# mLSTM output gates: the sum of logarithms and the product with z from VectorE to GpSimd, the norm's weight into h's product

## Chip, cores and metric

One core of a Trainium2 chip runs the whole program. The metric is the device time of one execution in microseconds; the median of several runs is compared.

## What is computed

One layer of an encoder, 1024 rows by 1024 channels, all float32: a pre-norm, one wide input projection, an mLSTM branch of 4 heads in both directions, a differential attention branch of 8 heads, a gated merge, an output projection, a post-norm. The change touches only the output gate of the mLSTM branch:

```python
h = h2[:B] + jnp.flip(h2[B:], 2)                      # both directions
h = _rmsnorm(h.transpose(0, 2, 1, 3), m_norm_g.reshape(M_HEADS, M_V_DIM))
h_a = jax.nn.sigmoid(m_o) * h.reshape(B, S, M_WIDTH) * jax.nn.silu(m_z)
```

## The kernel before

The program is written by hand: each engine has its own instruction list, and semaphores order them. The heads of the mLSTM run one after the other, heads 0 to 2 in a loop, head 3 written out (`last`).

**Projection tiles.** The input projection runs in tiles of 128 output columns by all 1024 rows, eight tiles to a head (0: o, 1: z of the first 128 channels; 2: o, 3: z of the second 128; 4 and 5: q and k of the next head; 6 and 7: v of the next head). Each float32 weight tile is held as a high and a low part, so a half tile (512 rows) is 24 matmuls of 128x512. A tile's life: SP loads it (`load_weights`, two buffers); ScalarE writes the high part (`split_high`, L1599), which it issues right after it has read the second half of the tile two before; GpSimd writes the low part in four pieces of 128x256 (`split_weights`, L590); TensorE multiplies (`proj_half`, L696), half 0 into PSUM bank 0, half 1 into bank 1, each only when ScalarE has read the half before it in that bank (`read_half`, L1606).

**A head on TensorE** (`m_head`, L856). Steps t = 0 to 7 each pair a half tile with the small products of two chunks (one per direction, `m_products`). Then come tile 4's second half, tile 5's first, the first round of transposes of h (`h_rounds`, L785, behind the norm's `hs_done`), tile 5's second half, the second h round, tiles 6 and 7 with the transposes of v and k between.

**The gate.** A head has two parts e = 0, 1 of 128 channels. With a = sigmoid(o) and silu(z) = z * sigmoid(z), the kernel forms sigmoid(o) * sigmoid(z) = exp(-(ln(1+exp(-o)) + ln(1+exp(-z)))). VectorE clamps (`gate_clamp`, L1219), ScalarE takes exp and ln of each (`gate_exp_ln`, L1614, L1616), VectorE adds the two (`gate_sum`, L1224), ScalarE takes the exponential (`gate_exp`, L1739), VectorE multiplies z by the norm's weight `hg` and by that (`gate_final`, L1229), and `h_out` (L1331) multiplies the transposed h in PSUM by the result. For e = 0 the sum is in step 5 and the product in step 6 (`m_step`, L1235); for e = 1 both stand behind the norm's scaling (L1385), ahead of `h_out(h, 0)` and of the next head's convolution taps (`conv_taps`, L1118: per channel group one tensor_scalar, three products with addition, one clamp, all 128x1024). The sums, logarithms and the convolution's second group share the buffer `ab` (sigmoid_work).

**ScalarE's order at a head's end** (`m_head`, L1831): the norm's squares, ln and exp (L1842 to L1848); exp and ln of z for e = 1; read of tile 4's second half and high split of tile 6; `gate_exp(h, 1)`; read of tile 5's first half; the stores of h; read of tile 5's second half and high split of tile 7; reads of v, the convolution's sigmoids.

**GpSimd's order** (L624 to L648): the low splits of tiles 0 to 7, then the masks of the next head's decay arguments (`w_arguments`, L633, eight pieces), head after head. In the last head, rotation of the first attention query (`rope`) follows the splits, and VectorE does shuffles and the first key's rotation (`rope_first_k`) instead of taps.

Of the kernel before, what the change touches and what calls it, by code (L numbers as in the profile page):

```python
# [14 lines left out]
HALF = 512  # L15
MH, MQK, MV = 4, 128, 256
# [16 lines left out]
G_M = 8  # L33
# [10 lines left out]
ALU = mybir.AluOpType  # L44
# [6 lines left out]
QUARTER = 2 * P  # L51
QUARTERS = D // QUARTER
# [43 lines left out]
def is_zero(h):  # L96

    return isinstance(h, int) and h == 0
# [21 lines left out]
def hybrid_block(nc, x, pre_norm_g, w_in, conv_w, conv_b, gate_b, m_norm_g, lambda_qk, a_norm_g,  # L120
                 w_branch_m, w_branch_a, b_merge, w_out, post_norm_g, consts, out):
    ctx = ExitStack()
    with ctx:
# [6 lines left out]
        def signal(name, per_head=1, base=0):  # L130
            return Signal(sem(name), per_head, base)
# [200 lines left out]
        state_done = signal("state_done", 7)  # L332
        chi_done = signal("chi_done", 7)
        clo_done = signal("clo_done", 7)
        gate_dve = signal("gate_dve", 8)
        gate_act = signal("gate_act", 10)
        conv_dve = signal("conv_dve", 12)
        conv_act = signal("conv_act", 6)
# [234 lines left out]
        def _(pool):  # L573
# [53 lines left out]
            def w_arguments(h):  # L627
# [5 lines left out]
                        w = pool.tensor_tensor(at, masks_f[:, r].unsqueeze(1).to_broadcast([P, 2, P]), at, ALU.subtract)  # L633
                w.then_inc(w_arg_set, 1)

            w_arguments(0)
            with pool.Fori(0, MH - 1) as h:
                for j in range(8):
                    split_weights(G_M, 8, h, j)
                w_arguments(h + 1)  # L640
            for j in range(4):
                split_weights(G_M, 8, MH - 1, j)
            for j in range(4, 8):
                split_weights(G_M, 8, MH - 1, j)
            pool.wait_ge(rope_loaded, 16 * 2)
            rope(0, 0)
            pool.wait_ge(rope_done, 3 * 1 + 3)
# [377 lines left out]
        def _(dve):  # L1025
# [92 lines left out]
            def conv_taps(hn, j):  # L1118

                n = 5 * j  # L1120
                g, _ = tile_no(0, 0, 0, j) if is_zero(hn) else tile_no(G_M, 8, hn - 1, 4 + j)
                src, y = conv_in[j], conv_sum(hn, j)
                if j == 1:
                    dve.wait_ge(pads_set, hn + 1)
                dve.wait_ge(proj_read, 2 * g + 2)
                dve.tensor_scalar(y, src[:, 0:S], hcv[:, j, 0:1], hcv[:, j, CONV:CONV + 1],
                                  ALU.mult, ALU.add).then_inc(conv_dve.sem, 1)
                for w in range(1, CONV):
                    dve.wait_ge(conv_dve.sem, conv_dve.after(hn, n + w - 1))
                    dve.scalar_tensor_tensor(y, src[:, w:w + S], hcv[:, j, w:w + 1], y,  # L1130
                                             ALU.mult, ALU.add).then_inc(conv_dve.sem, 1)
                dve.wait_ge(conv_dve.sem, conv_dve.after(hn, n + CONV - 1))
                dve.tensor_scalar(qkf[:, j], y, -1.0, LARGEST, ALU.mult, ALU.min).then_inc(conv_dve.sem, 1)
# [78 lines left out]
            def gate_clamp(h, e, part):  # L1212

                g, _ = tile_no(G_M, 8, h, 2 * e + part)
                dve.wait_ge(proj_read, 2 * g + 2)
                src = rawb[:] if part == 0 else zg[:, e]
                if part == 0 and e == 1:
                    dve.wait_ge(gate_dve.sem, gate_dve.after(h, 2))
                dve.tensor_scalar(ab[:, part], src, -1.0, LARGEST, ALU.mult, ALU.min).then_inc(gate_dve.sem, 1)  # L1219

            def gate_sum(h, e):

                dve.wait_ge(gate_act.sem, gate_act.after(h, 5 * e + 3))
                dve.tensor_tensor(ab[:, 1], ab[:, 0], ab[:, 1], ALU.add).then_inc(gate_dve.sem, 1)  # L1224

            def gate_final(h, e):

                dve.wait_ge(gate_act.sem, gate_act.after(h, 5 * e + 4))
                dve.scalar_tensor_tensor(zg[:, e], zg[:, e], hg[:, e:e + 1], ab[:, 1], ALU.mult,  # L1229
                                         ALU.mult).then_inc(gate_dve.sem, 1)  # L1230

            def chunk(r, t):
                return t if r == 0 else NC - 1 - t
# [1 line left out]
            def m_step(h, t):  # L1235
# [20 lines left out]
                if t == 2:  # L1256
                    gate_clamp(h, 0, 0)
                elif t == 4:
                    gate_clamp(h, 0, 1)
                elif t == 5:  # L1260
                    gate_sum(h, 0)
                elif t == 6:
                    gate_final(h, 0)
                    gate_clamp(h, 1, 0)

                if t > 0:
# [57 lines left out]
            def h_out(h, e):  # L1324


                for k in (2 * e, 2 * e + 1):
                    i = k % 2
                    dve.wait_ge(tr_done.sem, tr_done.after(h, k))
                    dve.wait_ge(spilled_m[i], 16 * (2 * h + (e + 1)))  # L1330
                    dve.tensor_tensor(hst[:, i], ps[:, (7, 2)[i], :], zg[:, e, i * HALF:(i + 1) * HALF],  # L1331
                                      ALU.mult).then_inc(tr_read.sem, 1)

            def shuffle(hh, n):

# [35 lines left out]
            def m_head(h, last):  # L1371
# [12 lines left out]
                for c in range(NC):  # L1384
                    d = dve.tensor_scalar(hacc[:, c], hacc[:, c], hstat[:, 1, c:c + 1], None, ALU.mult)  # L1385
                d.then_inc(hs_done.sem, 1)
                gate_sum(h, 1)
                gate_final(h, 1)
                h_out(h, 0)
                if not last:  # L1390
                    conv_taps(h + 1, 0)
# [198 lines left out]
        def _(act):  # L1590
# [140 lines left out]
                return t if r == 0 else NC - 1 - t  # L1731

            def gate_exp_ln(h, e, part):
                act.wait_ge(gate_dve.sem, gate_dve.after(h, 4 * e + part))
                exp_ln(ab[:, part], gate_act.sem, gate_act.after(h, 5 * e + 2 * part))

            def gate_exp(h, e):
                act.wait_ge(gate_dve.sem, gate_dve.after(h, 4 * e + 2))
                act.activation(ab[:, 1], ab[:, 1], ACT.Exp, scale=-1.0).then_inc(gate_act.sem, 1)  # L1739

            def read_oz(h, n):
# [356 lines left out]
```

## Time and profile before

| | us |
|---|---|
| median of 3 runs | 1660.07 (1657.18 to 1660.17) |
| profiled execution | 1660.44, of which the span 1658.4 |
| the four mLSTM heads | about 133 to 600 of the span, some 117 each |
| busy: TensorE, VectorE, ScalarE, GpSimd | 1600.7, 985.6, 831.5, 542.7 |

A row of a timeline is a run of like instructions of one engine: its start, how long it lasts, engine, source line, operation, what it writes and reads, the count, and in brackets how long the engine was idle before it and on whom it waited. PE is TensorE, DVE VectorE, ACT ScalarE, POOL GpSimd.

### The profile page before, as it was taken

How to read it: one execution, taken by the hardware profiler on the slowest of the kernel's cores; microseconds unless marked ns; L12 is line 12 of the kernel's file. 1: busy time of each engine (PE TensorE's matmuls, PEld its weight loads, DVE VectorE, ACT ScalarE, POOL GpSimd, SP SyncE). 2: the span in 40 equal slices, each digit the busy share in tenths (PEclk: the TensorE clock that was granted, in tenths of full speed). 3: DMA queues.
4: the chain of work that ended last, by engine and by line, in shares of the span. 5: the costliest groups of instructions: out<-in, count | busy, mean ns of one | idle time of the engine just before them, and what ended most of it. 6: DMA issues, size and time to landing. Idle time of an engine off the chain costs nothing.

```text
span 1658.4 us, 23808 instructions
## 1 busy us (share of the span) xinstructions
PE 1600.7 (97%) x8311; PEld 1338.9 (81%) x8311; DVE 985.6 (59%) x1607; ACT 831.5 (50%) x1474; POOL 542.7 (33%) x589
## 2 busy tenths in 40 slices
PE   6999999999999999999999999999999998999998
PEld 5788888888888878787777778787878887888898
DVE  6803774765665667777777777777776112334313
ACT  5314654654655654646464646555555234555312
POOL 4242152252161255151414233333310333333560
PEclk8999999999999999999999999999999999999999
DMA  5131021121121231212121212111211535432432
GB/s 164 34 121 39 26 88 39 55 72 38 51 74 29 66 87 29 58 32 58 32 57 32 57 32 57 32 44 32 53 60 32 181 114 165 152 92 86 127 102 102
DMA packets 130138, 116.08 MB, mean 70 GB/s; under 512 B 5210, under 2 KB 116379, under 8 KB 129060
## 3 DMA queue, kind: packets, MB, share of 16 engines
q1 hardware_dynamic: 125476, 102.78, 21.8%
q10 hardware_dynamic: 4608, 12.58, 2.0%
q8 instruction: 33, 0.54, 0.1%
q14 instruction: 21, 0.17, 0.0%
HBM read 85.96 MB, written 21.00 MB: 64 GB/s over the span
## 4 chain that ended last, share of the span: by engine, by line
PE 70%; DVE 10%; ACT 9%; issue 8%; DMA 2%; DVEq 0%; ACTq 0%; SPq 0%
PE ps L696 50%; PE ps L704 6%; PE ps L1002 6%; PE ps L908 2%; PE ps L900 2%; ACT aT_split L1903 2%; DVE aT_split L1437 2%; DMA k_stack<-k_stack 2%; DVE negmax L1432 2%; ACT probs L1898 1%; PE ps L785 1%; DVE state_f L1293 1%; ACT num L1801 1%; ACT w_split L1599 1%; PE ps L723 1%
## 5 line engine op out<-in xcount | busy, mean ns | idle before, releaser
L696 PE MATMUL ps<-xn_split,w_split 128*128 128x512 f32 x4224 | 1012.0, 396 | 0.4 <-DVE gate_cols L1198 0.4
L696 PEld LDWEIGHTS ps<-xn_split,w_split 128*128 128x128 f32 x4224 | 788.3, 189 | 166.6 <-DVE gate_cols L1198 0.6
L590 POOL TENSOR_TENSOR w_split<-w_raw,w_split 128x256 fp32r<-128x256 f32 x384 | 327.7, 884 | 956.9 <-ACT w_split L1599 956.3
L1898 ACT ACTIVATE probs<-ps,negmax 128x1024 f32<-128x1024 f32 x128 | 143.0, 1117 | 129.6 <-DVE negmax L1432 129.6
L1432 DVE TENSOR_REDUCE negmax<-ps 128x1 f32<-128x1024 f32 x128 | 150.0, 1212 | 2.4 <-PE ps L900 2.4
L1437 DVE TENSOR_TENSOR aT_split<-ps,aT_split 128x512 fp32r<-128x512 f32 x128 | 88.4, 691 | 100.8 <-ACT aT_split L1903 99.9
L900 PE MATMUL ps<-k_stack,q_stack 128*128 128x512 f32 x512 | 133.7, 403 | 2.8 <-DMA k_stack<-k_stack 2.7
L900 PEld LDWEIGHTS ps<-k_stack,q_stack 128*128 128x128 f32 x512 | 91.4, 188 | 20.9 <-issue 3.3
L704 PEld LDWEIGHTS ps<-aT_split,va_split 128*128 128x128 f32 x768 | 95.1, 190 | 10.6 <-issue 7.1
L704 PE MATMUL ps<-aT_split,va_split 128*128 128x256 f32 x768 | 98.8, 285 | 2.5 <-DVE aT_split L1437 1.9
L1599 ACT ACTIVATE w_split<-w_raw 128x1024 fp32r<-128x1024 f32 x94 | 98.9, 1052 | 0.2
L908 PEld LDWEIGHTS ps<-ident,mix 128*128 128x128 f32 x512 | 57.4, 140 | 49.0 <-DVE aT_split L1437 33.5
L908 PE MATMUL ps<-ident,mix 128*128 128x128 f32 x512 | 80.5, 280 | 16.2 <-DVE aT_split L1437 13.4
L696 PE MATMUL ps<-h_split,w_split 128*128 128x512 f32 x384 | 90.1, 398 | 4.6 <-DVE h_split L1507 4.6
L1002 PEld LDWEIGHTS ps<-wo_split,h_split 128*128 128x128 f32 x768 | 92.3, 192 | 0.1
L1002 PE MATMUL ps<-wo_split,h_split 128*128 128x256 f32 x768 | 92.3, 283 | 0.0
L696 PEld LDWEIGHTS ps<-h_split,w_split 128*128 128x128 f32 x384 | 73.5, 192 | 21.3 <-issue 5.1
L1426 DVE SCALAR_TENSOR_TENSOR mix<-probs,rden,mix 128x1024 f32<-128x1024 f32 x64 | 82.2, 1285 | 2.3
L1606 ACT ACTIVATE v_f<-ps 128x512 f32<-128x512 f32 x56 | 33.4, 597 | 97.3 <-PE ps L696 97.0
L1903 ACT ACTIVATE aT_split<-ps 128x512 fp32r<-128x512 f32 x128 | 75.8, 592 | 7.8 <-PE ps L908 6.2
L601 POOL TENSOR_TENSOR qk_f<-qk_f,w_argument 128x512 f32<-128x512 f32 x30 | 39.5, 1317 | 75.5 <-DVE raw_b L1345 37.8
L1507 DVE TENSOR_TENSOR h_split<-h_split 128x1024 fp32r<-128x1024 f32 x8 | 13.1, 1642 | 77.2 <-ACT h_split L1989 77.2
(247 smaller groups left out, 1773.8 us busy)
## 6 DMA issues: line engine op xcount, KB each, us to landing
w_raw<-in_w_in SPq DMA_DIRECT2D x80, 512.0 KB, 3.9
k_stack<-k_stack SPq DMA_DIRECT2D x16, 512.0 KB, 4.2
qk_f<-spill_g SPq DMA_DIRECT2D x16, 512.0 KB, 3.6
spill_g<-qk_f ACTq DMA_DIRECT2D x12, 512.0 KB, 2.6
w_argument<-m_rows SPq DMA_DIRECT2D x8, 512.0 KB, 5.3
spill_m<-hT_f ACTq DMA_DIRECT2D x16, 256.0 KB, 2.2
spill_a<-o_out SPq DMA_DIRECT2D x32, 128.0 KB, 1.8
h_split<-spill_m SPq DMA_DIRECT2D x8, 512.0 KB, 5.0
```

The source lines that it names most:

```text
L590: lo = pool.tensor_tensor(wsp[b][:, 1, ks_], raw[b][:, ks_], wsp[b][:, 0, ks_].bitcast(F32), ALU.subtract)
L696: mm = pe.matmul(ps[:, half, :], wsp[b][:, wl, k, :], moving[:, xl, k, cols], start=(k == 0 and n == 0), stop=(k == KT - 1 and n == 2))
L704: mm = pe.matmul(dst, st(a), mv(b), start=(start and n == 0), stop=(stop and n == 2))
L900: mm = pe.matmul(ps[:, 2 + 2 * c + i, :], qs[:, c, q * P:(q + 1) * P], ks[:, c, b, i * HALF:(i + 1) * HALF], start=(b == 0), stop=(b == 1))
L908: mm = pe.transpose(ps[:, 6, n * P:(n + 1) * P], src, ident[:])
L1002: mm = pe.matmul(ps[:, bank_of(t), 0:QUARTER], ys[:, yl, k, at], wo[n % 2][:, wl, k, :], start=(k == 0 and i == 0), stop=(k == KT - 1 and ...
L1426: dve.scalar_tensor_tensor(am[b][:], pr[:, 1], rden[:, 1, 0:1], am[b][:], ALU.mult, ALU.add).then_inc(a_mix.sem, 1)
L1432: dve.tensor_reduce(nmax[:, q % 2, c:c + 1], ps[:, 2 + 2 * c:4 + 2 * c, :].rearrange("p b k -> p (b k)"), AX_X, ALU.max, negate=True).then ...
L1437: dve.tensor_tensor(dst(1), ps[:, 6, :].rearrange("p (k s) -> p k s", k=4), dst(0).bitcast(F32), ALU.subtract).then_inc(a_tr_read.sem, 1)
L1599: act.activation(wsp[b][:, 0], raw[b][:], ACT.Copy).then_inc(w_high, 1)
L1898: act.activation(pr[:, c], ps[:, 2 + 2 * c:4 + 2 * c, :].rearrange("p b k -> p (b k)"), ACT.Exp, bias=nmax[:, b, c:c + 1], accum_out=den[: ...
L1903: act.activation(dst, ps[:, 6, :].rearrange("p (k s) -> p k s", k=4), ACT.Copy).then_inc(a_tr_hi.sem, 1)
```

## The change

The sum of the logarithms (`gate_sum`) and the product with z (`gate_final`) go from VectorE to GpSimd, each in four pieces of 128x256. For e = 0 they stand behind the low split of tile 4, for e = 1 behind that of tile 6, both in GpSimd's order ahead of the next tile's split. The norm's weight `hg`, until now a factor of the product with z, becomes the scalar of `h_out`'s product, which turns from a tensor_tensor into a scalar_tensor_tensor. ScalarE's order is as before; its `gate_exp` waits for GpSimd's sum in place of VectorE's. The clamps of e = 1 wait for GpSimd's sum (first) and product (second) of e = 0; the next head's second convolution group waits for GpSimd's sum of e = 1; `h_out` waits for GpSimd's product of its e.

```diff
-        gate_dve = signal("gate_dve", 8)
+        gate_dve = signal("gate_dve", 4)
+        gate_pool = signal("gate_pool", 4)
...
+            def gates(h, e):
+                pieces = [slice(n * QUARTER, (n + 1) * QUARTER) for n in range(QUARTERS)]
+                pool.wait_ge(gate_act.sem, gate_act.after(h, 5 * e + 3))
+                for cols in pieces:
+                    g = pool.tensor_tensor(ab[:, 1, cols], ab[:, 0, cols], ab[:, 1, cols], ALU.add)
+                g.then_inc(gate_pool.sem, 1)
+                pool.wait_ge(gate_act.sem, gate_act.after(h, 5 * e + 4))
+                for cols in pieces:
+                    g = pool.tensor_tensor(zg[:, e, cols], zg[:, e, cols], ab[:, 1, cols], ALU.mult)
+                g.then_inc(gate_pool.sem, 1)
+            def m_tiles(h):
+                for j in range(8):
+                    split_weights(G_M, 8, h, j)
+                    if j in (4, 6):
+                        gates(h, j // 2 - 2)
...
             with pool.Fori(0, MH - 1) as h:
-                for j in range(8):
-                    split_weights(G_M, 8, h, j)
+                m_tiles(h)
                 w_arguments(h + 1)
...
                 if j == 1:
                     dve.wait_ge(pads_set, hn + 1)
+                    if not is_zero(hn):
+                        dve.wait_ge(gate_pool.sem, gate_pool.after(hn - 1, 2))
...
-                if part == 0 and e == 1:
-                    dve.wait_ge(gate_dve.sem, gate_dve.after(h, 2))
+                if e == 1:
+                    dve.wait_ge(gate_pool.sem, gate_pool.after(h, part))
...
-            def gate_sum(h, e):
-                dve.wait_ge(gate_act.sem, gate_act.after(h, 5 * e + 3))
-                dve.tensor_tensor(ab[:, 1], ab[:, 0], ab[:, 1], ALU.add).then_inc(gate_dve.sem, 1)
-            def gate_final(h, e):
-                dve.wait_ge(gate_act.sem, gate_act.after(h, 5 * e + 4))
-                dve.scalar_tensor_tensor(zg[:, e], zg[:, e], hg[:, e:e + 1], ab[:, 1], ALU.mult,
-                                         ALU.mult).then_inc(gate_dve.sem, 1)
...
-                elif t == 5:
-                    gate_sum(h, 0)
                 elif t == 6:
-                    gate_final(h, 0)
                     gate_clamp(h, 1, 0)
...
                     dve.wait_ge(spilled_m[i], 16 * (2 * h + (e + 1)))
-                    dve.tensor_tensor(hst[:, i], ps[:, (7, 2)[i], :], zg[:, e, i * HALF:(i + 1) * HALF],
-                                      ALU.mult).then_inc(tr_read.sem, 1)
+                    dve.wait_ge(gate_pool.sem, gate_pool.after(h, 2 * e + 1))
+                    dve.scalar_tensor_tensor(hst[:, i], ps[:, (7, 2)[i], :], hg[:, e:e + 1],
+                                             zg[:, e, i * HALF:(i + 1) * HALF], ALU.mult, ALU.mult).then_inc(tr_read.sem, 1)
...
                 d.then_inc(hs_done.sem, 1)
-                gate_sum(h, 1)
-                gate_final(h, 1)
                 h_out(h, 0)
...
             def gate_exp(h, e):
-                act.wait_ge(gate_dve.sem, gate_dve.after(h, 4 * e + 2))
+                act.wait_ge(gate_pool.sem, gate_pool.after(h, 2 * e))
```

## Rows read from the trace of the kernel before

**Rows 1.** Windows, second head: us, then busy us (instructions) of each engine.
```profile
250.00:367.00 117.00, 115.47 (x600) 98.25 (x599) 74.92 (x174) 64.46 (x131) 37.08 (x42) 0.99 0.19 54
```

**Rows 2.** Waits of TensorE, the four heads: us, times, longest.
```profile
PE ps L704 <- DVE pt_split L1245: 6.2, 8, 1.0
```

**Rows 3.** Timeline, TensorE, end of head: start, us, line, operation [idle before].
```profile
342.42 5.75 PE L696 MATMUL ps<-xn_split,w_split 128*128 128x512 f32 x24
...
348.01 1.03 PE L785 MATMUL ps<-ident,h_sum 128*128 128x128 f32 x8
...
348.80 14.68 PE L696 MATMUL ps<-xn_split,w_split 128*128 128x512 f32 x63
```

**Rows 4.** Timeline, ScalarE, end of the second head.
```profile
341.37 1.05 ACT L1599 ACTIVATE w_split<-w_raw 128x1024 fp32r<-128x1024 f32 x1
...
342.34 1.06 ACT L1739 ACTIVATE sigmoid_work<-sigmoid_work 128x1024 f32<-128x1024 f32 x1
...
343.31 0.58 ACT L1606 ACTIVATE v_f<-ps 128x512 f32<-128x512 f32 x1
```

**Rows 5.** Timeline, VectorE, end of the second head.
```profile
343.44 1.65 DVE L1229 SCALAR_TENSOR_TENSOR gate_z<-gate_z,head_gain,sigmoid_work 128x1024 f32<-128x1024 f32 x1 [1.13 <-ACT sigmoid_work L1739]
...
345.01 1.28 DVE L1331 TENSOR_TENSOR hT_f<-ps,gate_z 128x512 f32<-128x512 f32 x2
...
347.05 3.92 DVE L1130 SCALAR_TENSOR_TENSOR raw_b<-raw_a,head_conv,raw_b 128x1024 f32<-128x1024 f32 x3
...
353.30 5.02 DVE L1130 SCALAR_TENSOR_TENSOR sigmoid_work<-v_f,head_conv,sigmoid_work 128x1024 f32<-128x1024 f32 x3
```

**Rows 6.** Timeline, VectorE, steps 0, 5 and 6 of the second head.
```profile
275.43 1.35 DVE L1303 SCALAR_TENSOR_TENSOR den<-num,head_cols,den 128x1 f32<-128x1 f32 x2
...
314.38 1.23 DVE L1224 TENSOR_TENSOR sigmoid_work<-sigmoid_work 128x1024 f32<-128x1024 f32 x1 [1.43 <-ACT sigmoid_work L1616]
...
325.91 0.62 DVE L1300 TENSOR_SCALAR den<-num 128x2 f32<-128x2 f32 x1
...
326.56 0.35 DVE L1303 SCALAR_TENSOR_TENSOR den<-num,head_cols,den 128x1 f32<-128x1 f32 x2
```

**Rows 7.** Timeline, ScalarE, step 6 of the second head.
```profile
320.85 1.04 ACT L1739 ACTIVATE sigmoid_work<-sigmoid_work 128x1024 f32<-128x1024 f32 x1
...
323.22 0.83 ACT L1801 ACTIVATE num<-ps,head_cols 128x258 f32<-128x258 f32 x2
```

**Rows 8.** Timeline, GpSimd, the second head from step 4.
```profile
306.10 2.84 POOL L590 TENSOR_TENSOR w_split<-w_raw,w_split 128x256 fp32r<-128x256 f32 x4 [13.30 <-ACT w_split L1599]
...
323.46 3.04 POOL L590 TENSOR_TENSOR w_split<-w_raw,w_split 128x256 fp32r<-128x256 f32 x4 [14.52 <-ACT w_split L1599]
...
342.56 3.83 POOL L590 TENSOR_TENSOR w_split<-w_raw,w_split 128x256 fp32r<-128x256 f32 x4 [16.07 <-ACT w_split L1599]
...
349.89 5.66 POOL L590 TENSOR_TENSOR w_split<-w_raw,w_split 128x256 fp32r<-128x256 f32 x4 [3.50 <-ACT w_split L1599]
...
355.51 9.03 POOL L633 TENSOR_TENSOR w_argument<-masks_f,w_argument 128x256 f32<-128x256 f32 x8
```

**Rows 9.** Line L590, 349.8 to 355.5 us: single pieces, ns min/median/max.
```profile
L590 POOL TENSOR_TENSOR w_split<-w_raw,w_split x4: 1187/1432/1727, 349.9 to 353.8; 128x256 fp32r<-128x256 f32 x4
```

**Rows 10.** Timeline, TensorE, step 7 of the second head.
```profile
329.79 0.99 PE L704 MATMUL ps<-v_split,pt_split 128*128 128x258 f32 x6 [0.94 <-DVE pt_split L1245]
```

**Rows 11.** Timeline, TensorE, start of the first branch product.
```profile
1380.90 9.31 PE L696 MATMUL ps<-h_split,w_split 128*128 128x512 f32 x31 [4.64 <-DVE h_split L1507]
```

**Rows 12.** Windows, TensorE, just behind that: length, busy (instructions), granted clock, DMA.
```profile
1382.00:1384.00 2.00, 2.00 (x6) 0.50 0.99 401
```

**Rows 13.** Timeline, ScalarE, its first read of that product.
```profile
1388.70 0.60 ACT L1606 ACTIVATE f_branch<-ps 128x512 f32<-128x512 f32 x1 [3.00 <-PE ps L696]
```

**Rows 14.** Timeline, TensorE, last head and first attention scores.
```profile
580.40 22.24 PE L696 MATMUL ps<-xn_split,w_split 128*128 128x512 f32 x96
...
603.17 2.12 PE L900 MATMUL ps<-k_stack,q_stack 128*128 128x512 f32 x8 [0.53 <-DMA k_stack<-k_stack]
```

More of the change, by code:

```diff
@@ L634, in w_arguments @@
                 w.then_inc(w_arg_set, 1)
+            def gates(h, e):
[13 more added lines that the diff above has]
+                        gates(h, j // 2 - 2)
             w_arguments(0)
             with pool.Fori(0, MH - 1) as h:
-                for j in range(8):
-                    split_weights(G_M, 8, h, j)
+                m_tiles(h)
                 w_arguments(h + 1)
[L641 to L644, printed above, removed]
+            m_tiles(MH - 1)
             pool.wait_ge(rope_loaded, 16 * 2)
@@ L1733, in gate_exp_ln @@
             def gate_exp_ln(h, e, part):
-                act.wait_ge(gate_dve.sem, gate_dve.after(h, 4 * e + part))
+                act.wait_ge(gate_dve.sem, gate_dve.after(h, 2 * e + part))
                 exp_ln(ab[:, part], gate_act.sem, gate_act.after(h, 5 * e + 2 * part))
             def gate_exp(h, e):
-                act.wait_ge(gate_dve.sem, gate_dve.after(h, 4 * e + 2))
+                act.wait_ge(gate_pool.sem, gate_pool.after(h, 2 * e))
                 act.activation(ab[:, 1], ab[:, 1], ACT.Exp, scale=-1.0).then_inc(gate_act.sem, 1)
```

## Prediction, before the change was run

> **What bounds the kernel now.** I read the windows of the four mLSTM heads, then TensorE's waits inside them, then each engine's timeline from 290 to 370 us, the second head (all times below are of that head unless said). TensorE is busy for 115.47 of the 117 us of a head [rows 1]: the stage is as long as TensorE's work. In all four heads it waits 6.2 us for pt_split, eight times, none longer than 1.0 us [rows 2], and hardly for anything else. So this change can win at most those 6.2 us, and whatever takes an engine off TensorE's path is worth nothing beyond that. What can be lost is open: the reader should look at the end of a head, where TensorE runs tile 5's second half from 342.42, the second h round at 348.01 and tile 6 from 348.80 without a gap [rows 3]. Tile 6's first half writes the bank of tile 5's first half, so it may not begin before ScalarE has read that. ScalarE does so at 343.31, right behind the gate's last exponential at 342.34 and the high split of tile 6 at 341.37 [rows 4]. It is read 4.9 us before TensorE needs the bank (343.31 + 0.58 = 343.89, against 348.80).
>
> **Part 1: what leaves VectorE.** Per head two products (1.65 us for the second, at 343.44 [rows 5]) and two sums (1.23 us at 314.38 [rows 6]). The sum and product of e=0 lie in steps 5 and 6, and VectorE's next work there, the addition to num, waits for ScalarE's num at 323.22 + 0.83 = 324.05 anyway [rows 7], when gate_final and the clamp are through; in step 5 it is the same. Gain: nothing. The pair of e=1 lies ahead of h_out and the convolution taps; without it h_out begins at about 342.2 (its transposes end about then) instead of 345.01, and the taps at about 343.5 instead of 346.2. TensorE waited for neither, so this too gains nothing by itself; it moves the taps onto GpSimd's busiest moment. h_out's product keeps its form with a scalar more: 0.64 us each as now [rows 5], taken as unchanged (bounds: the 0.64 of its two-operand form, and half of the 1.31 us of a 1024-column product with a scalar).
>
> **Part 2: what GpSimd gets.** Per head 16 pieces of 128x256. Their nearest row is the weight split, four such pieces in 2.84 us with nothing in the way, 0.71 each (at 306.10 [rows 8]); beside VectorE's taps the four took 5.66 us, single pieces 1.19 to 1.73 us [rows 8, 9], and the taps 1.67 instead of 1.31 us each [rows 5]. The two engines plainly hold each other up.
>
> **e=0** comes behind split 4, which ends at 308.94; split 5 begins at 323.46, so 14.5 us are idle [rows 8]. The sum waits for the logarithm until about 314.4 as VectorE's did [rows 6] and is done by 317.3, ahead of the exponential of step 6 at 320.85 [rows 7]. The product begins when that ends, at 321.9, takes 2.84 us and, with the clamp ahead of it, ends at about 325.1. Queued behind it is split 5, which moves from 323.46 to 325.1 and ends at 328; tile 5 is wanted after tile 4's two halves (48 matmuls, 11.2 us, the second begins at 330.6), so that is covered. But its pieces now run beside VectorE's denominators of step 6, at 325.91. In step 0, with a split running, the pair of L1303 took 1.35 us, where it takes 0.35 at 326.56 [rows 6]. I take 1.1 us: the pair's 1.0 and a little for the state split behind it. This chain ends in pt_split of step 7, for which TensorE already waits 0.94 us [rows 10], so nothing hides it: 1.1 us a head, bounds 0 and 1.6. VectorE's two clamps of e=1 now wait for GpSimd: the first (in step 6) for a sum that ends at 317.3, the second (behind step 7) for a product that ends at 325.1; behind them stand the num additions and the norm, and neither is held.
>
> **e=1** is what decides. It comes behind split 6, which begins when ScalarE has written the high part, at 342.56. ScalarE's next instruction is the exponential of e=1, and it now waits for the sum: first split 6, then four sum pieces. Behind it in ScalarE's order stands the read of tile 5's first half, that TensorE wants at 348.80. The pieces one by one: two of the split run free (0.71 each), then the taps arrive at 343.5: one piece beside a scalar product (1.19), one beside a tap (1.7): split 6 ends at 346.9. Sum: two beside taps (1.7 each), one beside the clamp of the convolution (1.19), one free (0.71), since the second group of taps needs tile 5 and that is unread: 5.3 us, ending at 352.15. Then the exponential (0.97 to the next start) and the read (0.58) [rows 4]: 353.7. TensorE begins tile 6 at 353.75 instead of 348.80: **4.95 us** lost. The lower bound, with no piece held up, is 342.56 + 8 x 0.71 + 1.55 = 349.8, so 1.0 us lost; the upper, six of the eight pieces at 1.73, is 342.56 + 1.42 + 10.4 + 1.55 = 355.9, so 7.1.
>
> A rule of the Trainium skill bears on this: SBUF — State Buffer, section "Who interferes with whom", says that a VectorE instruction with two SBUF inputs and a GpSimd instruction that reads SBUF shut each other out, the second until the first is finished. The trace shows less than the full sum: a piece beside a 1.31 us tap took 1.73 us, not 0.71 + 1.31 = 2.02. By the rule as it stands the three pieces beside taps would be 0.3 us longer each, the stall 5.9 us, and the total 3 us higher; the row decides, and the sum above keeps its 1.7.
>
> **The clock.** Where the trace has such a wait, before the first branch product, TensorE stood for 4.64 us at 1380.90 and the granted clock was 0.50 (1.2 GHz) well after it, at 1382 to 1384. ScalarE got the first half, 24 matmuls, at 1388.70, 7.8 us after it began, where 24 at full clock take 5.75 [rows 3, 11 to 13]. So such a wait costs 2.05 us more. I add 2.05 us per head; bounds 0 (the wait leaves the clock alone) and 2.2.
>
> **Behind the stall.** The product of e=1 takes 4 pieces from 353.3 (two free, 1.19, 1.7: 357.6), split 7 then 5.66 us as now [rows 8], until 363.3. Tile 7 starts 11.2 us after tile 6, at 364.9 or later: covered by 1.6 us, more if the clock falls. The w arguments behind it (9.03 us [rows 8]) end at 372.3, the next head's split 0 at 376; its tile starts some 24.5 us after tile 6 (four halves and two rounds), at 378: covered by 2 us. h_out of e=1 waits for the product, long ready when the taps end; the second group of taps waits for the sum too, but later still for tile 5's second half, read behind the first. SP's loads follow the splits, at most 7 us later, each a tile ahead.
>
> **The last head** has shuffles in place of taps, so I take its eight pieces free: the lower bound above, 1.0 us, where TensorE starts tile 6 without a wait at 580.40 [rows 14], and no fall of the clock. The product of e=1 there holds h_out and, behind it on VectorE, the shuffle and rotation of the first attention keys; TensorE already waits 0.53 us for these at 603.17 [rows 14], so I take 0.3 us more, an estimate (bounds 0 and 1).
>
> **Sum.** Three heads x (4.95 + 2.05) = 21.0; last head 1.3; four heads x 1.1 = 4.4; gains 0. Together 26.7 us on the profiled execution's 1660.44 us (span 1658.4, and 2.0 around it): 1687.1. The median of the runs shown is 0.4 us lower: 1687.
>
> **The rivals.** (1) The stall is there but smaller, or the clock stays up. Bounds: 4 x 1.0 with nothing else gives 1664; 3 x 4.95 + 1.3 without clock and step 7 gives 1676. For it: pieces of 0.71 us where VectorE is idle. Against it: the taps lie exactly there. (2) The stall is worse: pieces always held up, 7.1 + 2.2 + 1.6 a head, and tile 7's split late by a further 1 us: up to 1697. Its margin is the 1.6 us above. (3) Faster: TensorE's waits for pt_split go, since VectorE is free of gate work in steps 5 to 7, worth up to 6.2 us, 1654. It decides only if the stall is under 1.5 us a head, that is if split 6 and sum take less than 6.2 us for eight pieces; then 1660 - 6.2 + 4 x 1.0 = 1658. Against it: both waits follow ScalarE's num, not the gates. (4) The change doesn't move anything: GpSimd's sum ends before 347.2, so ScalarE's read is in time, eight pieces in 4.6 us, 0.58 each, which no row has: 1660.
>
> **How the numbers follow.** Forecast (1680 to 1694) 0.60; rival 1 (1663.5 to 1680) 0.26; rival 2 (1694 and above) 0.06; rival 3 0.04; rival 4 0.04. The range takes the forecast and most of rival 1: 1667 to 1695. About 0.2% (3.3 us) is what can be told from no change: faster 0.03, same 0.06, slower 0.91.
>
> **What would show it.** Right: in the profile after, ScalarE's exponential L1739 of e=1 begins some 10 us after the high split of tile 6 and its wait names GpSimd's sum; TensorE has a wait of 4 to 5 us in three heads behind the second h round, ended by ScalarE's read; the granted clock after it is near 0.50; the split of tile 6 takes 4 us or more; the wait for pt_split in step 7 is about 2 us. Wrong: no wait of TensorE there (then a piece is cheaper than 0.6 us), full clock behind it, or step 7 as before.

## The result, and the profile after

The changed kernel takes 1679.89 us in the median of six runs (1672.36 to 1686.24), the kernel before 1658.7 us in six (1655.76 to 1660.17): a ratio of 1.0129, with a 95% interval of 1.0102 to 1.0156. It is 21.2 us slower; 1687 was predicted, in a range of 1667 to 1695. The execution profiled first is the shortest of the six (1672.36 us, span 1670.6). A second profile of the same kernel, from the experiments below, has a span of 1680.1 and stands nearer to the median, so both are shown.

The waits of TensorE in the four heads (time in all, how many, the longest), first in the first profile of the changed kernel:

```profile
PE ps L712 <- ACT v_f L1609: 7.8, 3, 4.6
PE ps L720 <- DVE pt_split L1252: 6.6, 8, 1.1
PE ps L720 <- DVE state_split L1315: 1.7, 4, 0.4
```

and then in the second (`a1_again`):

```profile
PE ps L712 <- ACT v_f L1609: 14.0, 3, 4.7
PE ps L720 <- DVE pt_split L1252: 6.6, 8, 1.1
PE ps L720 <- DVE state_split L1315: 1.7, 4, 0.4
PE ps L712 <- ACT qk_f L1609: 0.9, 1, 0.9
```

Before there were the eight waits for pt_split alone, 6.2 us [rows 2]. New are a wait for ScalarE's read (L1609) in front of tile 6, the predicted stall, and 0.4 us per head for the state. The chain behind the stall, in the second head of the first profile, GpSimd first:

```profile
345.02 3.29 POOL L591 TENSOR_TENSOR w_split<-w_raw,w_split 128x256 fp32r<-128x256 f32 x4 [15.67 <-ACT w_split L1602]
348.27 6.18 POOL L642 TENSOR_TENSOR sigmoid_work<-sigmoid_work 128x256 f32<-128x256 f32 x4
355.62 4.24 POOL L646 TENSOR_TENSOR gate_z<-gate_z,sigmoid_work 128x256 f32<-128x256 f32 x4 [1.17 <-ACT sigmoid_work L1742]
359.82 5.26 POOL L591 TENSOR_TENSOR w_split<-w_raw,w_split 128x256 fp32r<-128x256 f32 x4
```

then ScalarE:

```profile
343.84 1.04 ACT L1602 ACTIVATE w_split<-w_raw 128x1024 fp32r<-128x1024 f32 x1
354.49 1.06 ACT L1742 ACTIVATE sigmoid_work<-sigmoid_work 128x1024 f32<-128x1024 f32 x1 [9.61 <-POOL sigmoid_work L642]
...
355.45 1.06 ACT L1609 ACTIVATE v_f<-ps 128x512 f32<-128x512 f32 x2
```

VectorE:

```profile
345.00 1.41 DVE L1336 SCALAR_TENSOR_TENSOR hT_f<-ps,head_gain,gate_z 128x512 f32<-128x512 f32 x2 [1.37 <-PE ps L801]
346.33 1.39 DVE L1144 TENSOR_SCALAR raw_b<-raw_a,head_conv 128x1024 f32<-128x1024 f32 x1
347.75 4.99 DVE L1148 SCALAR_TENSOR_TENSOR raw_b<-raw_a,head_conv,raw_b 128x1024 f32<-128x1024 f32 x3
```

and TensorE:

```profile
344.88 5.75 PE L712 MATMUL ps<-xn_split,w_split 128*128 128x512 f32 x24
350.47 1.03 PE L801 MATMUL ps<-ident,h_sum 128*128 128x128 f32 x8
356.08 16.06 PE L712 MATMUL ps<-xn_split,w_split 128*128 128x512 f32 x63 [4.58 <-ACT v_f L1609]
```

Read them from the bottom up. TensorE stands 4.58 us until the read, which follows ScalarE's exponential at once. That exponential comes 10.65 us after the high split's start (354.49 - 343.84), where it followed directly before [rows 4], and its wait names GpSimd's sum. GpSimd has no gap: split 6 and the sum together take 345.02 to 354.45, 9.43 us for eight pieces that would take 5.7 us alone. In the same stretch lie VectorE's taps at 1.66 us each. And the 63 matmuls behind the stall take 16.06 us instead of 14.68 [rows 3]. The window over their start (length; busy time and count on TensorE, its weight loads, VectorE, ScalarE, GpSimd; then TensorE's granted clock, DMA share, GB/s) says why:

```profile
356.00:360.00 4.00, 3.92 (x11) 3.18 (x12) 3.38 (x3) 1.46 (x3) 4.00 (x5) 0.62 0.26 101
```

The granted clock is 0.62 as a mean of 4 us, so part of them ran at the lower level of 1.2 GHz. In the second profile the 63 matmuls of the second and third head are slower as well:

```profile
358.88 16.30 PE L712 MATMUL ps<-xn_split,w_split 128*128 128x512 f32 x63 [4.67 <-ACT v_f L1609]
...
482.69 17.59 PE L712 MATMUL ps<-xn_split,w_split 128*128 128x512 f32 x63 [4.67 <-ACT v_f L1609]
```

**Why two executions of one kernel differ by 10 us.** In the first head of the first profile the stall is only 1.59 us. TensorE, and below it GpSimd, in that head of the first profile:

```profile
211.53 1.07 PE L720 MATMUL ps<-v_split,pt_split 128*128 128x258 f32 x6 [1.05 <-DVE pt_split L1252]
212.40 12.70 PE L712 MATMUL ps<-xn_split,w_split 128*128 128x512 f32 x48
...
233.95 6.23 PE L712 MATMUL ps<-xn_split,w_split 128*128 128x512 f32 x26 [1.59 <-ACT v_f L1609]
```

```profile
224.31 2.82 POOL L591 TENSOR_TENSOR w_split<-w_raw,w_split 128x256 fp32r<-128x256 f32 x4 [15.68 <-ACT w_split L1602]
227.08 5.24 POOL L642 TENSOR_TENSOR sigmoid_work<-sigmoid_work 128x256 f32<-128x256 f32 x4
```

The same head in the second profile, TensorE and GpSimd:

```profile
212.98 0.99 PE L720 MATMUL ps<-v_split,pt_split 128*128 128x258 f32 x6 [1.04 <-DVE pt_split L1252]
213.81 11.15 PE L712 MATMUL ps<-xn_split,w_split 128*128 128x512 f32 x48
...
236.83 16.05 PE L712 MATMUL ps<-xn_split,w_split 128*128 128x512 f32 x63 [4.62 <-ACT v_f L1609]
```

```profile
225.76 3.29 POOL L591 TENSOR_TENSOR w_split<-w_raw,w_split 128x256 fp32r<-128x256 f32 x4 [15.68 <-ACT w_split L1602]
229.01 6.19 POOL L642 TENSOR_TENSOR sigmoid_work<-sigmoid_work 128x256 f32<-128x256 f32 x4
```

In the first profile the clock fell already behind step 7's wait: the 48 matmuls took 12.70 instead of 11.15 us (in the third head, where they took 12.42 us, the granted clock of the window 455 to 458 was 0.50). TensorE then came 1.5 us late to the transposes, h_out and the taps slid back with them, split 6 and the first piece of the sum ran undisturbed (split and sum end 8.01 us after the split's start, instead of 9.44), and TensorE itself arrived 1.5 us later. So 1.5 us of clock took 3.0 us off the stall, and no second fall followed it. That happened in heads 1 and 3 of the first profile and in none of the second, where the heads waited 4.62, 4.67 and 4.67 us. In the last head of the first profile the clock fell behind step 7 too (the 48 matmuls took 12.66 us), and no stall is left there; the second profile has one of 0.89 us, the wait for qk_f above.

### The profile page after: what moved, and what is told of

The parts are those of the page before. It is cut to its first block, busy times and chain, and to the rows that moved or that the text cites. A ratio compares the mean times of both kernels' runs of the same rounds, so it can differ in the third digit from the quotient of the medians.

```text
span 1670.6 us, 23884 instructions
## 1 busy us (share of the span) xinstructions
PE 1604.9 (96%) x8311; PEld 1340.5 (80%) x8311; DVE 974.8 (58%) x1591; ACT 831.0 (50%) x1474; POOL 588.7 (35%) x653
## 4 chain that ended last, share of the span: by engine, by line
PE 66%; ACT 11%; DVE 11%; issue 9%; POOL 1%; DMA 1%; ACTq 0%; DVEq 0%; SPq 0%; POOLq 0%
PE ps L712 48%; PE ps L720 6%; PE ps L1018 6%; PE ps L924 2%; ACT aT_split L1906 2%; PE ps L916 2%; DVE aT_split L1440 2%; DVE negmax L1435 2%; ACT probs L1901 1%; ACT num L1804 1%; DVE state_f L1297 1%; DMA k_stack<-k_stack 1%; POOL sigmoid_work L642 1%; ACT w_split L1602 1%; ACT sigmoid_work L1617 1%
## 5 line engine op out<-in xcount | busy, mean ns | idle before, releaser
L591 POOL TENSOR_TENSOR w_split<-w_raw,w_split 128x256 fp32r<-128x256 f32 x384 | 317.6, 857 | 877.7 <-ACT w_split L1602 877.1
L1609 ACT ACTIVATE v_f<-ps 128x512 f32<-128x512 f32 x56 | 33.1, 596 | 83.1 <-PE ps L712 81.1
```

The costliest lines, as they stand in the source:

```text
L591: lo = pool.tensor_tensor(wsp[b][:, 1, ks_], raw[b][:, ks_], wsp[b][:, 0, ks_].bitcast(F32), ALU.subtract)
```

## The experiments

All times are medians, and each ratio is to runs of the kernel before on the same chip. In the diffs, lines are cut to their core.

**The changed kernel again** (`a1_again`).

> The changed kernel once more, to read a second trace of it. The first trace is of a 1672 us execution, the shortest of six with a median of 1680. Theory (the clock's falls differ from execution to execution): the same three waits of TensorE for ScalarE's read at a head's end, between 1.6 and 4.6 us, and the same 1.05 us waits in step 7, but half clock in other places; time 1674 to 1686. Rival (the long executions have another wait that the first trace doesn't show): a wait of TensorE that is not in the first trace.

1680.01 us (1679.66 to 1682.02), ratio 1.013 [1.0113, 1.0147]. The result stands, and its profile is the second one above: the clock falls in other places, as the theory had it, and the wait of 0.89 us in the last head, which the first trace lacks, is the rival's share.

**The norm's weight alone** (`e4_weight_only`): sum and product stay on VectorE, `h_out` has the weight.

```diff
+                dve.tensor_tensor(zg[:, e], zg[:, e], ab[:, 1], ALU.mult).then_inc(gate_pool.sem, 1)   # gate_final, on VectorE
-                    if j in (4, 6):
-                        gates(h, j // 2 - 2)
```

> All gate work is on VectorE as before; only the norm's weight has moved from the product with z into h_out's product. Theory (neutral): within 2 us of the kernel before, h_out's two products 1.41 us instead of 1.28, the gate's products 0.05 us shorter or the same. Rival (the longer h_out counts): over 3 us slower.

1658.8 us, ratio 1.0000 [0.9989, 1.0011]. The weight's move costs nothing in the time. All sixteen of its products took 734 to 751 ns, where the sixteen before took 674 to 691: the 0.06 us more, 0.12 for the pair of [rows 5], come with the form, since this kernel has nothing of the gate on GpSimd, and nobody waits for them.

**Only e=0 on GpSimd** (`e2_only_e0`) and **only e=1 on GpSimd** (`e3_only_e1`): the other half stays where it was on VectorE.

```diff
-                    if j in (4, 6):
+                    if j == 4:      # e2; in e3: j == 6
                         gates(h, j // 2 - 2)
```

> Only the gate of e=0 is on GpSimd; that of e=1 is on VectorE as before. Theory (e=1 makes the stall at the head's end, e=0 the longer wait in step 7): no wait for ScalarE's read; step 7 waits of 1.05 and 0.4 us, half clock behind them in most heads; 1664 to 1670. Rival (e=0 is free since GpSimd idles 14.5 us there): 1658 to 1661.

> Only the gate of e=1 is on GpSimd; that of e=0 is on VectorE as before. Theory: step 7 waits as before (0.94, none for state_split), so no half clock ahead of the stall and nothing that hides it: waits of 4.6 us in three heads, each with half clock behind it, about 1 us in the last; 1676 to 1684, hardly less than the whole change. Rival (the two parts add up): 1668 to 1674.

e=0 alone: 1659.21 us, 1.0001 [0.9991, 1.0011], so the rival's time. e=1 alone: 1678.1 us, 1.0122 [1.0105, 1.0139], and in its profile the three stalls total 13.8 us. The loss is that of e=1. Yet step 7 did grow with e=0 alone. TensorE, steps 6 and 7 of the second head in `e2_only_e0`:

```profile
319.16 0.99 PE L720 MATMUL ps<-v_split,pt_split 128*128 128x258 f32 x6 [0.63 <-DVE pt_split L1260]
...
326.83 0.99 PE L720 MATMUL ps<-state_split,q_split 128*128 128x258 f32 x6 [0.42 <-DVE state_split L1323]
328.87 0.99 PE L720 MATMUL ps<-v_split,pt_split 128*128 128x258 f32 x6 [1.05 <-DVE pt_split L1260]
```

From one pt_split product to the next it is 9.71 us here and was 8.92 before, from the row below to that of [rows 10]: 0.79 us more.

```profile
320.87 0.99 PE L704 MATMUL ps<-v_split,pt_split 128*128 128x258 f32 x6 [0.59 <-DVE pt_split L1245]
```

VectorE, free of the gate's work of e=0, has nothing from that: its additions to num in steps 5 and 6 of this head, at 313.89 and 322.37, stood 2.65 and 1.88 us until ScalarE's num was there. The profiles show one thing that offsets the longer step 7. Before, the granted clock of heads 2 and 3 sinks for a moment just behind the 16 small matmuls of n_updates that begin a head; in `e2_only_e0` it does not. The kernel before, and then `e2_only_e0`, over the same stretch of the second head:

```profile
262.00:272.00 10.00, 10.00 (x49) 8.47 (x49) 1.47 (x4) 2.44 (x7) 0.00 (x0) 0.83 0.20 52
```

```profile
262.00:272.00 10.00, 10.00 (x64) 8.93 (x63) 1.95 (x6) 3.94 (x9) 0.00 (x0) 1.00 0.20 52
```

The first half tile takes 7.33 us there before, against 5.74 in heads without this: 1.6 us, twice. Against that, the third head of `e2_only_e0` has a fall behind step 7, where its 48 matmuls, at 445.58, take 12.76 instead of 11.17 us. Four times 0.79 lost, twice 1.6 regained and 1.6 lost again leaves 1.6 us, and by that much the heads of the two profiles differ (456.61 against 454.98 us, from the first n_updates to the first attention scores). So in these two executions the clock gives back half of what step 7 costs. Why the medians of ten and thirteen executions are equal to within 2 us was not settled, nor why the fall behind n_updates stays away.

**The taps wait for the sum** (`e5_taps_wait`): the changed kernel, in which the convolution's first group starts only when GpSimd's sum of e=1 is done, so the two engines don't meet there.

```diff
                 h_out(h, 0)
                 if not last:
+                    dve.wait_ge(gate_pool.sem, gate_pool.after(h, 2))
                     conv_taps(h + 1, 0)
```

> The changed kernel with one wait more: VectorE's first group of taps begins only when GpSimd has finished the sum of e=1, so that split 6 and the sum meet no tap. Theory (the stall's length is the taps' port conflicts): split 6 2.8 us, sum 2.85, so ScalarE's exponential comes 2.4 to 3.3 us sooner and TensorE's wait is 1.0 to 1.6 us where it was 4.6 and near 0 where it was 1.6: 4 to 10 us faster than the changed kernel although VectorE starts later, 1669 to 1676. Rival (the pieces are slow in themselves, or VectorE's delay costs as much): no faster than changed, or slower.

1666.55 us, 1.0044 [1.0029, 1.0058]: 13.3 us faster than the change (1679.89), by adding a wait, and more than was expected. GpSimd and then TensorE, second head:

```profile
342.43 2.84 POOL L591 TENSOR_TENSOR w_split<-w_raw,w_split 128x256 fp32r<-128x256 f32 x4 [15.67 <-ACT w_split L1603]
345.23 2.83 POOL L642 TENSOR_TENSOR sigmoid_work<-sigmoid_work 128x256 f32<-128x256 f32 x4
```

```profile
349.69 11.27 PE L712 MATMUL ps<-xn_split,w_split 128*128 128x512 f32 x48 [0.78 <-ACT v_f L1610]
361.76 3.71 PE L712 MATMUL ps<-xn_split,w_split 128*128 128x512 f32 x15 [0.81 <-ACT v_f L1610]
```

The eight pieces take 5.67 us instead of 9.43, and the stall is 0.78 us, near the 1.0 that the prediction gave as its lower bound. Behind it the clock stays up (48 matmuls in 11.27 us). So 3.8 us of the stall are the meeting of GpSimd's pieces with the taps: shown, not argued. The new wait of 0.81 us at 361.76 stands in front of tile 7. The profile puts it down to ScalarE's read, but split 7 ends only at 361.63 (it runs from 355.41 for 6.22 us beside the taps), and in the kernel tile 7's first half waits for split 7 and for the read of tile 6's first half, done by 356.1, not for this one. So it is the split, and the next kernel shows the same wait larger.

**ScalarE reads tile 5 first** (`e1_read_first`): the read that TensorE waits for goes ahead of the exponential that waits for GpSimd.

```diff
                 read_qk(h, 0, 1, last)
-                gate_exp(h, 1)
                 read_qk(h, 1, 0, last)
+                gate_exp(h, 1)
```

> Only ScalarE's order is altered: the read of tile 5's first half stands ahead of the exponential of e=1. Theory (TensorE stands because that read is queued behind an exponential that waits for GpSimd's sum): the wait of TensorE for ScalarE's read goes in all heads; the step 7 waits of 1.05 + 0.41 us stay, with the fall of the clock behind them; 1664 to 1670. Rival (GpSimd's work itself holds tile 6 or 7, or its port conflicts slow VectorE everywhere): 1675 to 1682, as changed.

1674.07 us, 1.0098 [1.0082, 1.0115]: 6 us better than the change, not the 10 to 16 expected. The stall in front of tile 6 is gone, and another took its place, TensorE's wait for the low split of tile 7: 7.0 us in three heads (1.29, 2.84 and 2.85). GpSimd and TensorE in the second head:

```profile
355.21 4.27 POOL L646 TENSOR_TENSOR gate_z<-gate_z,sigmoid_work 128x256 f32<-128x256 f32 x4 [1.17 <-ACT sigmoid_work L1742]
359.44 5.20 POOL L591 TENSOR_TENSOR w_split<-w_raw,w_split 128x256 fp32r<-128x256 f32 x4
```

```profile
350.69 11.25 PE L712 MATMUL ps<-xn_split,w_split 128*128 128x512 f32 x48
364.78 5.29 PE L712 MATMUL ps<-xn_split,w_split 128*128 128x512 f32 x15 [2.84 <-POOL w_split L591]
```

Tile 6 starts at once, at 350.69, so tile 7 is wanted at 361.9; but its high split still stands behind the waiting exponential (which waits 9.25 us, to 354.07; the high split begins at 355.76), and its low split behind the product, until 364.6. In the changed kernel the stall itself had covered this.

**The product last as well** (`e9_read_first_product_last`): as above, and GpSimd multiplies behind split 7.

```diff
                     split_weights(G_M, 8, h, j)
+                    if j == 6: gates_sum(h, 1)
+                    if j == 7: gates_product(h, 1)
```

> The read-first kernel (ScalarE reads tile 5's first half ahead of the exponential of e=1), and GpSimd's product of e=1 stands behind the split of tile 7 instead of ahead of it. Theory (with the read in time TensorE reaches tile 7 some 5 us sooner, and the product of 2.8 to 5.8 us ahead of split 7 then is not covered): TensorE's waits of 1.3 to 2.9 us for split 7 go, only the step 7 waits stay; 1658 to 1664. Rival (split 7 is late for its high part or for the taps, not for the product): the waits stay over 1 us, 1668 or more.

1671.55 us, 1.0092 [1.0071, 1.0113]: missed, and the rival's time. Split 7 still came too late by 1.22 and 1.32 us in the second and third head: it starts only when its high part is written, at 354.30 in the second, and its four pieces, now beside the second group's taps, took 6.18 us. The next head's tile 0 waits for its split there too, 0.79 and 0.69 us. And the last head shows a cost of its own: its product, now behind split 7, ends at 594.6, VectorE's h_out waits 11.67 us for it with the first attention keys queued behind, and TensorE waits for these:

```profile
613.28 2.93 PE L922 MATMUL ps<-k_stack,q_stack 128*128 128x512 f32 x6 [4.13 <-DMA k_stack<-k_stack]
```

**The sum ahead of split 6** (`e6_sum_first`): in the changed kernel, GpSimd's two jobs change places; sum of e=1, then split 6, then the product.

```diff
+                    if j == 6: gates_sum(h, 1)
                     split_weights(G_M, 8, h, j)
+                    if j == 6: gates_product(h, 1)
```

> The changed kernel with GpSimd's sum of e=1 ahead of split 6 instead of behind it; the product stays behind it. Theory (ScalarE's exponential waits mostly for split 6, and for that split's own wait for ScalarE's high part): the sum ends about 4 us after the logarithm, ScalarE's read is in time, no wait of TensorE there; only the step 7 waits stay; 1664 to 1670, as with the read first. Rival (split 6, now some 2 us later, holds tile 6): a wait of TensorE for GpSimd's split, 1672 or more.

1659.36 us, 1.0003 [0.9993, 1.0012]: better than expected, and all of the loss is gone. GpSimd, then ScalarE, then TensorE in the second head:

```profile
338.68 2.82 POOL L642 TENSOR_TENSOR sigmoid_work<-sigmoid_work 128x256 f32<-128x256 f32 x4 [14.18 <-ACT sigmoid_work L1625]
341.45 5.24 POOL L591 TENSOR_TENSOR w_split<-w_raw,w_split 128x256 fp32r<-128x256 f32 x4
```

```profile
341.53 1.06 ACT L1748 ACTIVATE sigmoid_work<-sigmoid_work 128x1024 f32<-128x1024 f32 x1 [1.50 <-POOL sigmoid_work L642]
```

```profile
346.83 14.70 PE L718 MATMUL ps<-xn_split,w_split 128*128 128x512 f32 x63 [0.18 <-POOL w_split L591]
```

The sum finds GpSimd idle and VectorE not yet at its taps, and takes 2.82 us; the split then meets the taps and TensorE waits 0.18 us for it. In the median the same work, in the other order, costs nothing that can be measured. The longer step 7 is still there: in this profile each of the first three heads takes 116.2 us from n_updates to n_updates, where the kernel before takes 114.93 in its first head and 116.5 in the second and third, in which the clock falls behind n_updates. Here it falls in none of them, as with e=0 alone.

**What bounds steps 6 and 7.** The prediction said of the eight waits for pt_split that they follow ScalarE's scaling of num, which stands behind the gate's exponentials and logarithms in ScalarE's order. Three kernels scale num ahead of the gate's work: with e=0 alone on GpSimd (`e8_only_e0_num_first`), with the sum ahead of the split (`e7_sum_first_num_first`), and in the kernel before, where the sum, the exponential and the product of e=0 also move one step on (`e10_before_num_first`; the clamp of the second part then waits for that product).

```diff
+                if t in (5, 6):          # in e10: (5, 6, 7)
+                    scale_inter()        # ScalarE: num <- ps, ahead of the gate's work
                 if t == 3:
                     gate_exp_ln(h, 0, 0)
...
-                elif t == 5:             # e10 only, VectorE
-                    gate_sum(h, 0)
                 elif t == 6:
-                    gate_final(h, 0)
+                    gate_sum(h, 0)
                     gate_clamp(h, 1, 0)
...
+                gate_final(h, 0)         # e10 only, ahead of the second clamp
                 gate_clamp(h, 1, 1)
```

> The kernel with only the gate of e=0 on GpSimd, and in steps 5 and 6 ScalarE scales num (L1804) ahead of its gate work and its reads instead of behind them; VectorE has no gate work of e=0 left that could hold num. Theory (the waits for pt_split of 0.6 and 1.05 us follow ScalarE's num, which stands behind 1 to 3 us of gate work): both waits fall under 0.3 us, the head's 115.7 us become about 114.2, 4 to 7 us less than with e=0 alone; 1651 to 1656, faster than the kernel before. Rival (another link of the chain, or the clock's falls, take the gain): 1657 to 1661.

> The kernel with GpSimd's sum of e=1 ahead of split 6, and in steps 5 and 6 ScalarE scales num ahead of its gate work. Theory: as with e=0 alone on GpSimd, the step 6 and 7 waits under 0.3 us; the 0.2 us wait for split 6 stays; 1651 to 1657. Rival (earlier steps leave split 6 or 7 later than TensorE): waits for GpSimd's splits of 0.5 us and more, 1657 to 1662.

> The kernel before, nothing of the gate on GpSimd. ScalarE scales num ahead of its gate work in steps 5, 6 and 7; VectorE's sum of e=0 moves from step 5 to step 6, its product behind step 7, the exponential of e=0 to step 7. Theory A: in the kernel before, both waits of TensorE for pt_split per head (0.6 and 0.94 us) come from num standing late in ScalarE's order, and where num came early in the two earlier kernels the gain was lost because VectorE then ran beside GpSimd's gate pieces. Here these pieces are gone, so both waits fall under 0.3 us, heads are some 1.2 us shorter and the time is 1652 to 1656. Rival B: VectorE, earlier, meets the weight split or another link that ends last instead, the waits stay above 0.6 us each, and the time is 1657 to 1661.

The first two missed: 1658.16 us, 1.0003 [0.9993, 1.0012], and 1657.89 us, 1.0001 [0.999, 1.0011]. Both have their rival's time; in the second TensorE's waits for pt_split are as in the first (1.71 us in step 7) and the wait for split 6 is 0.19 us, so not its rival's mechanism. The third hit in its time: 1651.45 us (1650.28 to 1652.17), 0.9958 [0.9945, 0.9972], the only version faster than the kernel before. Waits of TensorE in the heads, `e8_only_e0_num_first` and then `e10_before_num_first`:

```profile
PE ps L720 <- DVE pt_split L1260: 9.5, 8, 1.7
```

```profile
PE ps L704 <- DVE pt_split L1245: 2.2, 4, 0.5
```

In the first, VectorE comes to its work earlier and runs into GpSimd: in step 5 into the sum of e=0 (the two denominators take 1.28 us, and the wait of step 6 stays at 0.62), in step 6 into the product and split 5, which follow each other without a gap. GpSimd, then VectorE, in step 6:

```profile
320.68 2.84 POOL L646 TENSOR_TENSOR gate_z<-gate_z,sigmoid_work 128x256 f32<-128x256 f32 x4 [3.80 <-ACT sigmoid_work L1752]
323.48 3.47 POOL L591 TENSOR_TENSOR w_split<-w_raw,w_split 128x256 fp32r<-128x256 f32 x4
```

```profile
322.88 1.36 DVE L1315 SCALAR_TENSOR_TENSOR den<-num,head_cols,den 128x1 f32<-128x1 f32 x2
...
324.36 1.12 DVE L1323 TENSOR_TENSOR state_split<-state_f,state_split 128x516 fp32r<-128x516 f32 x1
325.40 1.84 DVE L1332 SCALAR_TENSOR_TENSOR h_sum<-num,den,h_sum 128x256 f32<-128x256 f32 x2
```

The two denominators take 1.36 instead of 0.35 us [rows 6], the state 1.12 instead of 0.68, the sum of h 1.84 instead of 0.87. In `e10_before_num_first` GpSimd has only split 5 there; the denominators still take 1.36, the state 0.67 and h 0.87, step 6 does not wait and step 7 waits 0.54, more than the 0.3 expected. Two steps together take 15.99 us instead of 17.32 (from the pt_split product of step 5 to that of step 7): 1.33 us a head, 5.3 in four. From the first n_updates to the first attention scores its profile has 7.0 us less than the kernel before (593.03 - 145.07 against 603.17 - 148.19); 1.6 of the rest is the second head's fall of the clock behind n_updates, which its profile lacks. Since num, sum, exponential and product moved together, what the earlier num alone is worth is not shown.

## Why the prediction was right

The direction, the place and the mechanism were as predicted, and the size was 5.5 us too large (26.7 against 21.2). The median, 1679.89 us, lies in the stated range, just below the forecast's own band (1680 to 1694) and in that of the first rival, a smaller stall or a clock that stays up. Both came: the second profile has the forecast's stall and clock in three heads, the first has the rival's in two of three. On which side of 1680 the median fell was luck. The terms, against the second profile:

| term, us | predicted | second profile |
|---|---|---|
| wait before tile 6, heads 1 to 3 | 14.85 | 13.96 (4.62 + 4.67 + 4.67) |
| clock behind it | 6.15 | 5.90 (63 matmuls in 16.05, 16.30, 17.59, each less 14.68) |
| wait in the last head | 1.0 | 0.89 |
| step 7, four heads | 4.4 | 3.2 (4 x 0.79) |
| first attention keys | 0.3 | -0.5 (the wait of 0.53 is gone) |
| sum of the heads | 26.7 | 23.4 |
| heads, first n_updates to first scores | | 24.0 (479.00 against 454.98) |
| ahead of the heads | 0 | -2.6 |

**The stall** is the term that carried the sum, and it was right piece by piece: the eight pieces were put at 9.6 us and took 9.43, the taps at 1.67 each and took 1.66; the wait was put at 4.95 and was 4.6 to 4.7. Split 6 was put at 4.3 us and the sum at 5.3; they took 3.3 and 6.2, since the taps came a little later than thought, so "the split takes 4 us or more" failed as a sign while the sum of the two held. By the rule of the Trainium skill that was weighed (SBUF — State Buffer, "Who interferes with whom"), that the second of two such instructions waits for all of the first, the stall would have been 5.9 by the prediction's estimate; the trace does not bear that out, with 4.6 to 4.7 us. Nor do single instructions: single taps beside pieces took 1.63 to 1.65 us and the pieces beside taps up to 1.72, where one behind the other would be 2.02.

**The clock** fell as predicted, but not always there. In the second profile the three falls cost 1.37, 1.62 and 2.91 us, on average 1.97 where 2.05 was taken. In the first profile it fell behind step 7 instead in two of the three heads, and took more off the stall than it cost. The prediction had no such case: it summed the terms as if each were independent, and here one shrinks another. Between n_updates and n_updates these two heads took 119.2 us each, and 123.4 and 125.1 in the second profile, 10.1 us more, about the distance between the two profiles (9.7).

**Step 7** was mis-sized: 1.1 us a head taken, 0.79 measured. Its mechanism was right in the row that it named, the denominators took 1.35 us, at 328.02 in the first profile (0.35 before). But it was counted as lengthening the wait of 0.94 by as much, to about 2 us. It shows mostly as three smaller things: a wait of 0.41 for the state, a wait of 1.05, and the state's product 0.99 instead of 0.88 us. The sign "about 2 us" therefore failed. And with e=0 alone the median did not move, so as a term of the total it was 4.4 against nothing that could be measured.

**The last head** was right in the stall (pieces free: 2.82 us for the split, 2.85 for the sum, in the first profile; the stall is that of the second) and wrong in the keys: tiles 6 and 7 ended later, by the stall or the clock, and the keys, held up less, were ready. The mechanism exists, as `e9_read_first_product_last` shows with 4.13 us, but not in this order.

**The cover of split 7** was read wrongly. The prediction gave split 7 a margin of 1.6 us, "covered". That margin was counted from a tile 6 already late by 4.95 us: it was made of the stall. Remove the stall and split 7 is late by 2.8 us (`e1_read_first`). This changed nothing in the predicted time, but it made the first remedy half as good as expected.

**The gains of nothing** held: VectorE had 10.8 us less to do (974.8 against 985.6), and no wait for pt_split got shorter. The reason given, that both waits follow ScalarE's num, is what `e2_only_e0` shows, where VectorE waits 2.65 and 1.88 us for num, and `e10_before_num_first` fits it. In step 5 of the kernel before it was a tie that the prediction read as a wait: the sum on VectorE ended at 315.61 us, ScalarE's num at 315.57.

**The base.** The sum was set on the profiled execution of before, 1660.44 us, and that one lost 2.6 us ahead of the heads that neither profile of the changed kernel loses: its first n_updates is at 148.19, theirs at 145.65 and 145.62, and from 18 to 30 us its granted clock is 0.50, theirs 1.00. Of the 7.1 us between 1687 and 1679.89, this stretch is 2.6, the terms above are 2.7 (26.7 against 24.0), and by 2.1 the execution of the second profile, 1682.02, lies above the median; 0.3 goes the other way. The execution of the first profile lies 7.5 below the median. How the runs without a profile divide between the two patterns isn't known.

## What to carry to other kernels

An engine with idle time isn't free at every moment: look at what stands behind the new work on its queue, and at what the neighbour does in just that stretch. Here the same four additions cost some 20 us in the median behind a weight split and nothing that could be measured ahead of it, and adding a wait to VectorE gave back 13. When a stall is removed, recount every cover that was measured from the stalled time. And a wait of the busiest engine is best followed to the order of the engine that ends it: scaling num earlier in ScalarE's list, with the gate's sum, exponential and product one step later, won 7 us, without moving any work to another engine.

## What was not expected of the hardware

- VectorE's smallest operations are held up as much as the large ones: two products of 128x1, 0.35 us alone, took 1.36 beside GpSimd's pieces, 0.5 us more for each. On a chain of small steps this counts for more than on the taps, where each lost 0.35 of 1.31 us.
- Waits of TensorE as short as those of step 7 (0.41 and 1.05 us, with one small product between) were followed by slower matmuls in three heads of the first profile (48 of them in 12.70, 12.42 and, in the last head, 12.66 us, with a granted clock of 0.50 to 0.55 behind the wait), and in none of the second (11.15 to 11.16 us), with the same waits. What decides between them stayed open.
- The product with a scalar as third operand took 737 ns in the median of sixteen per 128x512 with one input in PSUM, where the plain product took 678; the prediction had taken them as equal.
